# The transposed convolution input is stored channel first, through a small tile and an ACT copy

### What is the reference?

```python
proj = h @ w_in[l]                                    # 8 parts of 1024 columns
q_in, f_logit, i_in, o_gate, glu_v, glu_g, gate_a, gate_b = jnp.split(proj, IN_SPLITS, axis=-1)
# mixer A: HGRN2, 8 heads, chunks of 64 frames
o = hgrn2_recurrence(q, k, v, g)
o = (rms_norm(o, hg_norm_g[l]).reshape(bsz, seq, HG_VWIDTH) * jax.nn.silu(o_gate)).astype(dtype)
y_a = o @ w_hg_out[l]
# mixer B: convolution module
u = glu_v * jax.nn.sigmoid(glu_g)                     # (B,S,1024)
u = causal_depthwise_conv(u, conv_w[l], conv_b[l])    # 31 taps, frame t sees t-30..t, per channel
u = jax.nn.silu(layer_norm(u, conv_ln_g[l], conv_ln_b[l]))
y_b = u @ w_conv_out[l]
mixed = jax.nn.sigmoid(gate_a) * y_a + jax.nn.sigmoid(gate_b) * y_b
h = layer_norm(DEEPNORM_ALPHA * h + mixed @ w_out[l], ln1_g[l], ln1_b[l])
ffn = (jax.nn.silu(ffn_g) * ffn_u) @ w_ffn_out[l]     # ffn_g, ffn_u = split(h @ w_ffn_in[l])
h = layer_norm(DEEPNORM_ALPHA * h + ffn, ln2_g[l], ln2_b[l])
```

### Which lines change?

`vtr` writes to one of two small tiles `ut`, a new copy on ACT takes them to U2, and U2 has channel before block, with 129 elements for each channel and the zero in front of each. The two matmuls of a channel read 128 elements side by side.

```diff
-        U2 = b("U2", [129, 32], BF16)
+        U2 = b("U2", [32, 129], BF16)
...
+        utb = [b(f"ut{p}", [TS], BF16) for p in range(2)]
...
-        memset(U2[0, :], 0.0)
+        memset(U2[:, 0:1], 0.0)
...
-            vtr(U2[1 + 16 * t:17 + 16 * t, :].r("p q c -> p (q c)"), u.all())
+            ut, _ = ring(utb, "utb")
+            vtr(ut.all(), u.all())
+            act(U2[:, 1 + 16 * t:17 + 16 * t], ut.all().r("p (q c) -> p c q", c=32), AF.Copy)
...
-                    mm(pv(ps, i * 128, i * 128 + 128), tpt[ci, 0, :], U2[1:129, cc], True, False)
-                    mm(pv(ps, i * 128, i * 128 + 128), tpt[ci, 1, :], U2[0:128, cc], False, True)
+                    mm(pv(ps, i * 128, i * 128 + 128), tpt[ci, 0, :], U2[cc, 1:129], True, False)
+                    mm(pv(ps, i * 128, i * 128 + 128), tpt[ci, 1, :], U2[cc, 0:128], False, True)
```

### What does the profiler show before the change?

One profiled execution on the slowest core, in us unless ns is written; L12 is line 12 of the kernel. 1 busy time (PEld: TensorE's weight loads), 2 busy tenths in 40 slices (PEclk: granted clock), 3 DMA queues, 4 the chain that ended last, 5 costly groups with the idle time before them and its releaser, 6 DMA issues.

```text
span 2516.4 us, 40601 instructions; the slowest of 8 cores (2514.4 to 2516.4 us)
## 1 busy us (share of the span) xinstructions
PE 2419.2 (96%) x14144; PEld 1206.8 (48%) x14144; DVE 1308.6 (52%) x1974; ACT 1108.3 (44%) x1611; POOL 388.2 (15%) x516
## 2 busy tenths in 40 slices
PE   6999999999999988999999979999999999999996
PEld 3555555555555544444444434444444444444443
DVE  3654756556565586555454353545454545445333
ACT  3766657666676587444443223232322222323120
POOL 4433434333343243000000000000000000000000
PEclk9989999899999899999999989999999999999998
DMA  9553563535534237453335343433434343424140
GB/s 160 86 100 51 96 106 55 96 57 93 100 56 92 52 109 129 109 104 84 87 72 136 93 138 126 131 128 117 151 109 136 126 140 110 158 84 159 51 167 34
DMA packets 95831, 263.57 MB, mean 105 GB/s; under 512 B 9904, under 2 KB 34480, under 8 KB 92208
## 3 DMA queue, kind: packets, MB, share of 16 engines
q1 hardware_dynamic: 76720, 195.43, 24.4%
q0 software_dynamic: 18912, 65.54, 18.2%
HBM read 276.14 MB, written 61.87 MB: 134 GB/s over the span
## 4 chain that ended last, share of the span: by engine, by line
PE 88%; DVE 4%; issue 4%; ACT 2%; POOL 1%; DMA 1%; DVEq 0%; ACTq 0%; POOLq 0%
PE psb L409 87%; PE psb L414 1%; ACT L430 1%; DVE sb_YT L478 1%; DVE sb_Tb L462 1%; ACT sb_F L430 1%; DMA sb_xT<-xt 1%; DVE sb_F L597 0%; DVE sb_Qp L438 0%; DVE sb_Am L438 0%; DVE sb_vt L469 0%; DVE sb_R L438 0%; ACT sb_rso L430 0%; DVE sb_Kb L438 0%; POOL sb_Kc L438 0%
## 5 line engine op out<-in xcount | busy, mean ns | idle before, releaser
L409 PE MATMUL psb<-sb_xT,sb_W 128*128 128x512 bf16 x2560 | 755.7, 387 | 27.7 <-DMA sb_W<-w 10.7
L409 PE MATMUL psb<-sb_hT,sb_f1r 128*128 128x512 bf16 x2816 | 673.2, 379 | 0.0
L430 ACT ACT_TABLE_LOAD x266 | 341.3, 1283 | 377.7 <-DVE sb_mv L888 198.4
L409 PEld LDWEIGHTS psb<-sb_hT,sb_f1r 128*128 128x128 bf16 x2816 | 273.1, 98 | 325.4 <-issue 0.5
L409 PE MATMUL psb<-sb_W,sb_xT 128*128 128x128 bf16 x2048 | 404.1, 221 | 5.6 <-DVE sb_vt L469 3.5
L409 PE MATMUL psb<-sb_wf,sb_actb 128*128 128x512 bf16 x1408 | 340.2, 379 | 0.0
L409 PEld LDWEIGHTS psb<-sb_xT,sb_W 128*128 128x128 bf16 x2560 | 241.9, 99 | 198.4 <-issue 45.7
L409 PE MATMUL psb<-sb_xT,sb_wj 128*128 128x512 bf16 x1024 | 312.2, 381 | 1.4 <-DVE sb_sab L462 1.0
L438 DVE TENSOR_TENSOR sb_actb<-sb_sg,psb 128x512 bf16<-128x512 f32 x176 | 117.5, 684 | 248.9 <-PE psb L409 152.8
L409 PEld LDWEIGHTS psb<-sb_W,sb_xT 128*128 128x128 bf16 x2048 | 195.9, 99 | 83.3 <-issue 12.5
L430 ACT ACTIVATE sb_sg<-psb 128x512 f32<-128x512 f32 x176 | 101.7, 596 | 273.3 <-PE psb L409 271.0
(11 more groups left out here) (88 smaller groups left out, 2745.7 us busy)
## 6 DMA issues: line engine op xcount, KB each, us to landing
sb_f1r<-f1D SPq DMA_DIRECT2D x176, 512.0 KB, 4.0
sb_Tp<-tp POOLq DMA_DIRECT2D x32, 512.0 KB, 6.7
yD<-sb_YT SPq DMA_DIRECT2D x32, 512.0 KB, 5.8
sb_y<-yD SPq DMA_DIRECT2D x64, 256.0 KB, 4.4
sb_R<-x SPq DMA_DIRECT2D x32, 512.0 KB, 3.5
out<-sb_R SPq DMA_DIRECT2D x32, 512.0 KB, 3.1
sb_W<-w POOLq DMA_DIRECT2D x48, 256.0 KB, 5.3
f1D<-wf POOLq DMA_DIRECT2D x22, 512.0 KB, 7.1
```

The lines of the kernel that those rows point to most:

```text
L409: return P.add("pe", lambda e: e.matmul(o, lhsT=l, rhs=r, start=start, stop=stop), ks(lhsT, rhs), out.k, dur=max(60, fsz(r)) / 2400.0 + 0. ...
L430: return P.add("act", lambda e: e.activation(out=o, in_=i, func=func, **kw), rd, out.k, dur=0.19 + fsz(o) / 1200.0 + 0.09 * ptr, tbl=ACT_S ...
```

### How long did it take before?

| | before |
|---|---|
| time, median of 3 runs | 2518.36 us |
| the profiled execution's own time | 2518.01 us |
| its span, slowest core | 2516.4 us |
| PE busy | 2419.2 us (96%) |
| DVE busy | 1308.6 us (52%) |
| ACT busy | 1108.3 us (44%) |
| POOL busy | 388.2 us (15%) |
| chain that ended last | PE 88%, DVE 4%, issue 4%, ACT 2% |
| matmuls `psb<-sb_U,sb_Tp`, 512 of them | first 125.5 us, last 873.4 us |

### What was expected?

TensorE was taken to bound the kernel where the change acts. From 2518 us, 82 for strided reads and 10 for other matmuls came off, 8 for copies and 6 for waits were added: 2440 us, range 2420 to 2466.

### Did it help?

Change in run time: -2.8%.

The kernel with the change takes 2447.64 us in the median against 2517.83 us before (now the median of 4 runs), a ratio of 0.9721 with a 95% interval of 0.9704 to 0.9738, that is 70.2 us less. The forecast was 2440 us. The profiled execution's span is 2446.6 us. Single runs disturbed for reasons outside the kernel (2709.64 us here) are left out of every ratio, but they count in the medians, which they lift by about 1 us at most.

A forecast was written before the change was run, and what follows sets the result against it.

The forecast's parts named there:

- A convolution matmul costs 0.217 us only because of the stride: Convolution: 512 matmuls reading U2 at a stride of 32 elements each cost 0.16 us more than contiguous ones; 82 us saved.
- The other matmuls gain 10 us: Some eight matmuls behind each of eight convolution bursts run at clock 0.50; 10 us saved if the clock stays up.
- The added copies take 38 to 60 us on ACT: 64 copies into U2 on ACT; on the path one copy and one more handover before each convolution, about 8 us lost.
- PE meets more waits because it is quicker, 6 us: PE, once quicker, waits more often for ACT and DVE; an estimated 6 us lost.
- The way to the other side: Rival: switching weights and accumulation groups costs the 0.217 us, and copies delay ACT's chain: 2530 us; chance of slower 0.03.

### Why was the prediction right?

The main cause: the two matmuls of a channel read U2 with 64 bytes between elements. On core 1, 512 such matmuls cost 108.6 us from start to start, and 33.6 us once they read contiguously. Reading contiguously with nothing else changed, not even the order of instructions (in a kernel whose convolution then mixes channels and blocks), took the kernel from 2517.7 to 2433.8 us; putting the stride back under the full change took it from 2447.6 to 2526.1 us.

- **A convolution matmul costs 0.217 us only because of the stride, and falls to the 0.056 us of others with 128 columns, 82 us in all: right, a little too large.** Measured 75.0 us on core 1. The 0.217 us holds at either clock where these matmuls follow one another. Behind a matmul of another kind it shows as 199 ns at full clock, and the matmul that follows carries about 20 ns. That moves 2.9 us of the gain into the next term; it is not a smaller price. What the 0.056 us left out is the clock after the change: the mean is then 66 ns, since 419 take 58 ns, but 89 still run at half clock and take 105, 4.9 us more than forecast.
- **The other matmuls gain 10 us, since the clock stays up: right.** They gained 12.4 us, and 11.2 us with the contiguous reads alone. Of the 12.4 about 9 come from the clock (38.9 us at half clock became 21.1) and 2.9 are the part of the strided reads that their followers carried. On the slowest core the granted clock before was 0.50 in the first burst of strided matmuls, though PE was recorded busy all the time; on core 1 it was 1.00 from 125.6 to 129.4 us in that burst and 0.50 from 130 to 140 us, with PE busy throughout. With contiguous reads and nothing else changed it was 1.00 there on every core, and with strided reads and the copy 0.50 again. The Trainium skill, "TensorE: Matmul & The Clock Gate", Part 1, says that the clock goes between 1.2 and 2.4 GHz by how busy the PE has been; the two levels are those of this trace, but here a PE busy in every record of a stretch was at the lower one, so the recorded busy share wouldn't have foretold it.
- **The added copies take 38 to 60 us on ACT, which has slack, and cost about one handover in each of eight convolutions, 8 us: the kind of loss right, the size too small and the reason off.** The copies took 1076 ns each, 68.9 us, and they and the order that came with them cost 13.8 us of the kernel's time (2447.6 against 2433.8 us without them). With copies of 232 ns in the same order, in a kernel that leaves the rest of the convolution's input at zero, 10.2 of these were gone, and on the median core of each die all but 1 to 2 us. So it is ACT's time more than the handover. Part of the way it takes is seen on core 1: PE's waits for U2 itself fall by 3.1 us with the short copies. And ahead of the first convolution the change makes PE wait 3.41 us in place of 1.43. On core 1 the clock falls to 0.50 in that wait; in all, the convolution matmuls cost 33.6 us with the copy and 30.3 without. That the copies also hold up ACT's other work in its queue, and so results that PE needs, is likely and wasn't shown wait by wait. ACT was busy 640 us of the stage's 976 before and 698 of 906 after: slack in the sum didn't make the copies free.
- **PE meets more waits because it is quicker, 6 us: right, a little too large.** With the contiguous reads alone idle time rose by 1.0 us and the last matmuls ahead of gaps by 3.2, 4.2 us together. What was given back in the change as made, 17.1 us in gaps, came for the larger part, 12.9 us, with the copy and the new order.
- **The way to the other side, that switching weights and accumulation groups is the cost: refuted.** With the same weights and groups and other addresses the same matmul took 58 ns.

The sum was 2440 us and the measured time 2447.6 us, inside the range of 2420 to 2466: 7 us from the first term, 3 us more given back than the 14 forecast (8 for the copy, 6 for waits), less 2 us that the other matmuls gave more.

### What carries over to other kernels?

When TensorE is "busy" 96%, read the distance between the starts of matmuls with the same number of columns; one operand whose matmuls cost several times as much as the others' is worth a new layout, and the granted clock beside it tells whether its neighbours pay too. Look at the matmul behind it as well, since it can carry part of the cost. Elements of a moving operand should lie side by side: 8 bytes from one to the next made a matmul of 128 columns cost 1.8 times as much here, 16 bytes 3.7 times. Price the rearrangement on the engine that does it with its own access pattern: scattered writes made DVE's transpose 3.5 times as long, and reads 64 bytes apart with writes in runs of 16 elements made ACT's copy 1.7 times as long, and even on an engine with slack 69 us of copies cost 14 us of time.

### What was not expected of the hardware?

- TensorE's cost of a stride doesn't grow from 16 to 64 bytes between elements (216 and 207 ns for 128 columns at full clock, in kernels that differ in the layout of U2), and where strided matmuls follow one another it doesn't depend on the clock: with 64 bytes 217 ns at full and at half clock, while a contiguous read goes from 58 to 105 ns.
- The cost of a strided matmul shows partly on the next one: at full clock it took 199 ns itself behind a matmul of another kind, and the matmul of 512 columns behind it 235 ns instead of 216.
- ACT's copy of 512 bf16 elements took 629 ns contiguously, 630 ns when it read runs of 4 elements that lie 64 bytes apart (with U2 in groups of 4 channels), but 1076 ns when it read single elements 64 bytes apart and wrote runs of 16.
- DVE's 32 x 32 transpose of 128 x 512 bf16 took 707 ns with contiguous writes and 2451 ns with writes of 2 bytes, 258 bytes apart.
